# The norm ahead of a state-space layer done by trios and scaled through TensorE, with its modulation group run at the end of the mixture before it

**Profile.** How to read it: one execution, slowest core, us unless ns; L and a number is a source line. 1 busy time by engine, 2 the same in 40 slices (tenths; PEclk the granted TensorE clock), 3 DMA queues, 4 the chain that set the end, 5 groups by cost and what they waited for, 6 DMA issues and landing times. The chain is left out here.

```text
span 3996.5 us, 60016 instructions
## 1 busy us (share of the span) xinstructions
PE 3549.3 (89%) x23179; PEld 3030.6 (76%) x23179; DVE 1468.9 (37%) x2300; ACT 1215.8 (30%) x1975; POOL 1206.8 (30%) x771
## 2 busy tenths in 40 slices
PE   6999999776999999977999997798897499999996
PEld 3588888664899999966989994466454499999995
DVE  2256565526211111115004447887442611111222
ACT  2134444412222233224212220365222123322232
POOL 0100000100444555532110015797000045555542
PEclk8999999996999999988999998899998599999998
DMA  7110000036888888754222237854532478878885
GB/s 298 49 37 7 10 9 7 38 126 260 292 295 294 295 291 282 276 191 150 81 72 73 78 118 288 306 195 162 198 147 104 168 256 292 283 276 285 295 291 194
DMA packets 336636, 735.80 MB, mean 184 GB/s; under 512 B 24733, under 2 KB 82546, under 8 KB 317746
## 3 DMA queue, kind: packets, MB, share of 16 engines
q1 hardware_dynamic: 300160, 630.60, 43.4%
q0 software_dynamic: 25504, 73.15, 6.3%
q10 hardware_dynamic: 10898, 31.07, 2.0%
HBM read 635.78 MB, written 98.99 MB: 184 GB/s over the span
## 5 line engine op out<-in xcount | busy, mean ns | idle before, releaser
L1579 POOL TENSOR_TENSOR moe_wd_lo<-moe_wd,moe_wd_hi 128x2048 fp32r<-128x2048 f32 x128 | 576.1, 4538 | 17.2 <-ACT moe_wd_hi L1677 16.5
L1638 PE MATMUL banks<-moe_xT,mix_wg 128*128 128x144 f32 x4096 | 522.7, 288 | 3.3 <-ACT moe_xT L1671 3.3
L1638 PEld LDWEIGHTS banks<-moe_xT,mix_wg 128*128 128x128 f32 x4096 | 515.2, 192 | 6.8 <-issue 4.1
L1638 PE MATMUL banks<-moe_xT,mix_wu 128*128 128x144 f32 x4096 | 517.5, 286 | 0.0
L1638 PEld LDWEIGHTS banks<-moe_xT,mix_wu 128*128 128x128 f32 x4096 | 508.2, 190 | 0.0
L1737 DVE TENSOR_TENSOR moe_hid_p<-moe_sg,banks 128x96 f32<-128x96 f32 (+1 forms) x96 | 23.4, 244 | 882.8 <-ACT moe_sg L1693 882.8
L1569 POOL DMA_INDIRECT res<-moe_sg,moe_id_s x32 | 52.0, 1625 | 706.1 <-DVE moe_sg L1755 706.1
L1677 ACT CAST moe_wd_hi<-moe_wd 128x2048 fp32r<-128x2048 f32 x128 | 236.5, 1896 | 33.7 <-DMA moe_wd<-in_moe_w_down 33.4
L99 PE MATMUL banks<-moe_wd_hi,moe_hid_hi 128*128 128x512 f32 x512 | 205.8, 402 | 0.0
L100 PE MATMUL banks<-moe_wd_lo,moe_hid_hi 128*128 128x512 f32 x512 | 202.5, 396 | 0.0
L101 PE MATMUL banks<-moe_wd_hi,moe_hid_lo 128*128 128x512 f32 x512 | 202.5, 395 | 0.0
(11 more groups left out here) (437 smaller groups left out, 7406.0 us busy)
## 6 DMA issues: line engine op xcount, KB each, us to landing
mix_wg<-in_moe_w_gate SPq DMA_DIRECT2D x64, 2048.0 KB, 8.0
mix_wu<-in_moe_w_up SPq DMA_DIRECT2D x64, 2048.0 KB, 12.9
moe_wd<-in_moe_w_down SPq DMA_DIRECT2D x64, 2048.0 KB, 18.1
d_hin<-states_h ACTq DMA_DIRECT2D x18, 1024.0 KB, 8.8
ssd_hin<-d_hin SPq DMA_DIRECT2D x18, 1024.0 KB, 7.9
topk_m_w<-in_w_mod SPq DMA_DIRECT2D x16, 1024.0 KB, 8.6
wo_whole<-in_w_mod SPq DMA_DIRECT2D x12, 1024.0 KB, 7.6
room<-d_xs SPq DMA_DIRECT2D x10, 1024.0 KB, 9.3
```

What stands on the lines that cost most here:

```text
L1579: pool.tensor_tensor(wd_lo[:, half, ks], wd[:, half, ks], wd_hi[:, half, ks].bitcast(F32), ALU.subtract).then_inc(dlo_ok, 1)
L1638: last = pe.matmul(PS[:, bank, CAP * (f - a):CAP * (f - a + 1)], w[:, f // 4, k, P * (f % 4):P * (f % 4) + P], xT[:, k, :], start=(k == 0) ...
```

**Old kernel.**

- time, median of 3 (lowest to highest): 3994.99 us (3993.58 to 3995.36)
- span of the profiled execution: 3996.5 us
- PE busy, share of the span: 3549.3 us, 89%
- PEld busy: 3030.6 us, 76%
- DVE busy: 1468.9 us, 37%
- ACT busy: 1215.8 us, 30%
- POOL busy: 1206.8 us, 30%
- DMA: 735.80 MB, mean 184 GB/s

**Computes.**

```python
def rms_norm(x, g):
    xf = x.astype(jnp.float32)
    y = xf * lax.rsqrt(jnp.mean(xf * xf, axis=-1, keepdims=True) + EPS)
    return (y * g.astype(jnp.float32)).astype(x.dtype)

def modulation(cond, w_mod, b_mod):
    m = jax.nn.silu(cond) @ w_mod + b_mod
    return jnp.split(m, N_MOD, axis=-1)
...
    for l in range(DEPTH):
        sh1p, sc1p, g1p, sh2p, sc2p, g2p = modulation(c_ctx, w_mod[l], b_mod[l])
        sh1s, sc1s, g1s, sh2s, sc2s, g2s = modulation(c[:, None, :], w_mod[l], b_mod[l])
        hp = rms_norm(xp, norm1_g[l]) * (1.0 + sc1p) + sh1p
        hs = rms_norm(xs, norm1_g[l]) * (1.0 + sc1s) + sh1s
...
            op, h_f, h_b = bidir_mamba2(hp, zero, zero, *ssm)
            os_, _, _ = bidir_mamba2(hs, state_ssm[:, j, 0], state_ssm[:, j, 1], *ssm)
...
        xp = xp + g1p * op
        xs = xs + g1s * os_
        moe = (moe_w_router[l], moe_w_gate[l], moe_w_up[l], moe_w_down[l])
        xp = xp + g2p * expert_choice_moe(rms_norm(xp, norm2_g[l]) * (1.0 + sc2p) + sh2p, *moe)
        xs = xs + g2s * expert_choice_moe(rms_norm(xs, norm2_g[l]) * (1.0 + sc2s) + sh2s, *moe)
```

**Modification.**

- The old `norm` is split in two functions. `norm_router` is the old code for the norms ahead of the mixtures, with nothing else altered. `norm_split` is new, for the norm ahead of the state-space layer.
- In `norm_split` the squares, the square root and the reciprocal are taken for each trio of blocks. VectorE multiplies the identity by the reciprocals, which gives a 128x128 diagonal matrix for each block. TensorE multiplies the raw block by this matrix, which transposes and scales it at once; the scaled copy of the block is gone. The rounding to `h_hi` moves from ScalarE to GpSimd, and the subtraction for `h_lo` from GpSimd to VectorE. The loops are unrolled.
- The third modulation group of layer 1 leaves the norm's stage. It runs behind the last expert of the first mixture; its eight loads go to the parts of the gate and up weights' buffers that the last expert has read.
- In both mixtures the prompt rows are added to the residual ahead of the sample rows.

```diff
--- before.py
+++ after.py
@@ -148,24 +148,26 @@
     R = 4
     ROWS, COLS = 7, 6
 
-    def __init__(self, st, g, io, l, groups, ring=4, room=None):
+    def __init__(self, st, g, io, l, groups, ring=4, room=()):
 
         self.g, self.io, self.l, self.groups, self.R = g, io, l, groups, ring
-        n_room = room.shape[1] if room is not None else 0
-        own = st.sb("m_w", [P, ring - n_room, 4, 512])
-        self.w = [room[:, i] for i in range(n_room)] + [own[:, i] for i in range(ring - n_room)]
+        own = st.sb("m_w", [P, ring - len(room), 4, 512]) if ring > len(room) else None
+        self.w = list(room) + [own[:, i] for i in range(ring - len(room))]
         self.row = st.sb("m_row", [P, 512])
         self.w_in = [st.sem(f"m_w_in{i}") for i in range(ring)]
         self.row_mm, self.row_ok = st.sem("m_row_mm"), st.sem("m_row_ok")
         self.col_mm, self.col_ok, self.done = st.sem("m_col_mm"), st.sem("m_col_ok"), st.sem("m_done")
 
+    def load(self, sp, n):
+        i, k = self.groups[n // KD], n % KD
+        sp.dma_start(self.w[n % self.R].rearrange("p u n -> p (u n)"),
+                     self.io["w_mod"][self.l, P * k:P * k + P, 2048 * i:2048 * i + 2048]).then_inc(self.w_in[n % self.R], 16)
+
     def sync(self, sp):
         for n in range(KD * len(self.groups)):
-            i, k = self.groups[n // KD], n % KD
             if n >= self.R:
                 sp.wait_ge(self.row_mm, n - self.R + 1)
-            sp.dma_start(self.w[n % self.R].rearrange("p u n -> p (u n)"),
-                         self.io["w_mod"][self.l, P * k:P * k + P, 2048 * i:2048 * i + 2048]).then_inc(self.w_in[n % self.R], 16)
+            self.load(sp, n)
 
     def tensor(self, pe, at, k0=0, k1=KD):
 
@@ -238,7 +240,7 @@
         x_in = [st.sem(f"x_in{i}") for i in range(3)]
         sq, ms, rt, rs, xn_ok = st.sem("sq"), st.sem("ms"), st.sem("rt"), st.sem("rs"), st.sem("xn_ok")
         turned, ev_a, ev_d = st.sem("turned"), st.sem("ev_a"), st.sem("ev_d")
-        mod = Modulation(st, g, io, 0, [0, 1], room=room)
+        mod = Modulation(st, g, io, 0, [0, 1], room=[room[:, i] for i in range(2)])
         PS = g.PS
 
         def out_cols(i, u):
...
+def norm_split(nc, g, io, layer, hT, q):
+    h_hi, h_lo = hT
+    KV = KD // 2
+    ACT_K = KD - KV
+    with Stage(nc, f"norm{layer}0") as st:
+        x = q.norm_x
+        junk = st.sb("junk", [P, D])
+        ssq = st.sb("ssq", [P, NB])
+        root = st.sb("root", [P, NB])
+        rstd = st.sb("rstd", [P, NB])
+        scale = st.sb("scale", [P, NB, P])
+        hs = st.sb("hs", [P, 3, KD, P])
+        x_in = [st.sem(f"x_in{i}") for i in range(3)]
+        sq, ms, rt, rs, sc_ok = st.sem("sq"), st.sem("ms"), st.sem("rt"), st.sem("rs"), st.sem("sc_ok")
+        mm, ev_a, ev_d = st.sem("mm"), st.sem("ev_a"), st.sem("ev_d")
+        hi_ok, lo_ok = st.sem("hi_ok"), st.sem("lo_ok")
+        PS = g.PS
+        def trio(t, i):
+            return t[:, 3 * i:3 * i + 3]
+        def cols(b):
+            return slice(P * b, P * b + P)
+        def gain(k, b):
+            return g.gain[:, layer, 0, k, b:b + 1]
+        def shift(k, b):
+            return g.shift[:, layer, 0, k, b:b + 1]
+        def turned(b, k):
+            return PS[:, 2 * (b % 3) + k // 4, P * (k % 4):P * (k % 4) + P]
+        with nc.Block(no_gpsimd_drain=True) as block:
+            @block.sync
+            def _(sp):
+                for i in range(3):
+                    sp.dma_start(x[:, 3 * i:3 * i + 3], g.res.rearrange("(b p) d -> p b d", p=P)[:, 3 * i:3 * i + 3]
+                                 ).then_inc(x_in[i], 16)
+                sp.dma_start(q.z_wdt, io["ssm_w_in"][0].rearrange("(k p) n -> p k n", p=P)[:, :, DI + CONV:IN_DIM]
+                             ).then_inc(q.z_wdt_in, 16)
+            @block.scalar
+            def _(act):
+                def squares(i):
+                    act.wait_ge(x_in[i], 16)
+                    for b in range(3 * i, 3 * i + 3):
+                        if b:
+                            act.wait_ge(sq, b)
+                        act.activation(junk[:], x[:, b], ACT.Square, accum_out=ssq[:, b:b + 1]).then_inc(sq, 1)
+                    act.wait_ge(ms, i + 1)
+                    act.activation(trio(root, i), trio(ssq, i), ACT.Sqrt).then_inc(rt, 1)
+                def evacuate(b):
+                    act.wait_ge(mm, 2 * b + 2)
+                    if b >= 3:
+                        act.wait_ge(lo_ok, b - 2)
+                    for k in range(KV, KD):
+                        act.activation(hs[:, b % 3, k], turned(b, k), ACT.Identity, scale=gain(k, b), bias=shift(k, b)).then_inc(ev_a, 1)
+                squares(0)
+                squares(1)
+                for b in range(NB):
+                    if b == 2:
+                        squares(2)
+                    evacuate(b)
+            @block.gpsimd
+            def _(pool):
+                for b in range(NB):
+                    pool.wait_ge(ev_a, ACT_K * b + ACT_K)
+                    pool.wait_ge(ev_d, KV * b + KV)
+                    pool.tensor_copy(h_hi[:, :, cols(b)], hs[:, b % 3]).then_inc(hi_ok, 1)
+            @block.vector
+            def _(dve):
+                def scales(i):
+                    dve.wait_ge(sq, 3 * i + 3)
+                    dve.tensor_scalar(trio(ssq, i), trio(ssq, i), 1.0 / D, EPS, ALU.mult, ALU.add).then_inc(ms, 1)
+                    dve.wait_ge(rt, i + 1)
+                    dve.reciprocal(trio(rstd, i), trio(root, i)).then_inc(rs, 1)
+                    dve.wait_ge(rs, i + 1)
+                    for b in range(3 * i, 3 * i + 3):
+                        dve.tensor_scalar(scale[:, b], g.ident[:], rstd[:, b:b + 1], None, ALU.mult).then_inc(sc_ok, 1)
+                def evacuate(b):
+                    dve.wait_ge(mm, 2 * b + 1)
+                    if b >= 3:
+                        dve.wait_ge(lo_ok, b - 2)
+                    for k in range(KV):
+                        dve.tensor_scalar(hs[:, b % 3, k], turned(b, k), gain(k, b), shift(k, b), ALU.mult, ALU.add).then_inc(ev_d, 1)
+                def rest(b):
+                    dve.wait_ge(hi_ok, b + 1)
+                    dve.tensor_tensor(h_lo[:, :, cols(b)], hs[:, b % 3], h_hi[:, :, cols(b)].bitcast(F32), ALU.subtract).then_inc(lo_ok, 1)
+                scales(0)
+                scales(1)
+                evacuate(0)
+                for b in range(NB):
+                    if b == 1:
+                        scales(2)
+                    if b + 1 < NB:
+                        evacuate(b + 1)
+                    rest(b)
+            @block.tensor
+            def _(pe):
+                for b in range(NB):
+                    pe.wait_ge(sc_ok, b + 1)
+                    if b >= 3:
+                        pe.wait_ge(ev_a, ACT_K * (b - 2))
+                        pe.wait_ge(ev_d, KV * (b - 2))
+                    for k in range(KD):
+                        last = pe.matmul(turned(b, k), x[:, b, P * k:P * k + P], scale[:, b], start=True, stop=True)
+                        if k % 4 == 3:
+                            last.then_inc(mm, 1)
...
@@ -606,7 +675,7 @@
         kc_ok, fold, k2_ok, lat_ok = st.sem("kc_ok"), st.sem("fold"), st.sem("k2_ok"), st.sem("lat_ok")
         tp, cache_ok, out_ok, stored = st.sem("tp"), st.sem("cache_ok"), st.sem("out_ok"), st.sem("stored")
         hi_ok, lo_ok = st.sem("hi_ok"), st.sem("lo_ok")
-        mod = Modulation(st, g, io, 0, [2], room=m.wo_whole)
+        mod = Modulation(st, g, io, 0, [2], room=[m.wo_whole[:, i] for i in range(2)])
         PS = g.PS
         NM = KQ + KKV
 
@@ -1511,6 +1580,10 @@
         ys_ok, yp_ok = st.sem("ys_ok"), st.sem("yp_ok")
         clear, g2_in, g2_mm, g2_ok = st.sem("clear"), st.sem("g2_in"), st.sem("g2_mm"), st.sem("g2_ok")
         PS = g.PS
+        mod = None
+        if layer + 1 < DEPTH:
+            room = [w[:, half, 4 * a:4 * a + 4] for half in range(2) for w in (wg, wu) for a in range(2)]
+            mod = Modulation(st, g, io, layer + 1, [2], ring=KD, room=room)
         TRIOS = [(0, 3), (3, 6), (6, 8)]
         normed_p = g.normed.rearrange("t (k p) -> (t k) p", p=P)
         res_p = g.res.rearrange("t (k p) -> (t k) p", p=P)
@@ -1545,6 +1618,14 @@
                         sp.wait_ge(p_mm, e)
                         sp.wait_ge(dlo_ok, 4 * e - 2 + 2 * half)
                         load_down(e, half)
+                if mod:
+
+                    for n in range(KD):
+                        if n == 0:
+                            sp.wait_ge(half_gu, NE)
+                        if n == 4:
+                            sp.wait_ge(gu_mm, 3 * NE)
+                        mod.load(sp, n)
 
             @block.gpsimd
             def _(pool):
@@ -1565,12 +1646,12 @@
                     pool.tensor_copy(id_s[:, 1:2], g.row_s[:, bass.ds(e, 1)]).then_inc(id_ok, 1)
                     pool.tensor_copy(id_p[:, 1:2], g.row_p[:, bass.ds(e, 1)]).then_inc(id_ok, 1)
```

(137 more changed lines are left out.)

**Predicted.** The change was taken to act in one serial stretch, the first mixture's end and the following norm, where TensorE mostly waits. The terms 2.3 - 12.5 - 0.5 gave -10.7 us, so 3984.3 us, range 3980 to 3989.

**Outcome.** The kernel needs nearly the same time, 0.38% less.

The changed kernel takes 3981.4 us (3979.24 to 3982.31), against 3994.99 us before. The ratio is 0.9962, with a 95% interval of 0.9951 to 0.9974, so 10 to 20 us less. It is faster. The profiled execution after has a span of 3980.0 us against 3996.5.

The account below looks back on a forecast made before the run.

Parts of the forecast that it names:

- the sum: Whole kernel: 2.3 us more in the first mixture's end, 12.5 less in the norm, 0.5 less in the second mixture's end.
- the norm's new length: Norm ahead of the state-space layer, from its loads to the next stage's: 49 us instead of 61.5, 12.5 us less.
- the second part: In that norm, from the first trio's landing until the third trio's scales exist: some 19.5 us.
- the third part: In that norm, VectorE sets the pace: 2.75 us a block for seven blocks, last cast and subtraction, 20.5 us in all.
- the modulation's wait behind the blocks: In that norm's stage, a wait said to be gone, counted within the 12.5 us gain without its own size.
- The mixture's end: First mixture's end: the moved group's eight k steps add 7.3 us of products; the norm's loads go out 2.3 us later.
- Prompt rows first: Second mixture's end: adding prompt rows ahead of sample rows gains perhaps 0.5 us, a guess.
- The strongest way to the other side: In the norm, GpSimd's unpriced cast takes 5.5 us a block and sets the pace; kernel at 4007 us; slower 0.03.

**Why the prediction had the direction right and the size too small.**

The forecast was faster, at 3984.3 us, 10.7 us less than before; 3981.4 us was measured, and by the ratio it is 10 to 20 us less. The median lies in the forecast range of 3980 to 3989 us; the ratio times 3994.99 us gives 3979.8 us, just under it. The changed stretch itself, from the first mixture's last product to the load of the stage behind the norm, is 16.6 us shorter in the traces, where the sum had 10.2 us for it.

**Main cause.** The stage of the norm ahead of the state-space layer fell from 61.5 to 44.2 us, and read by the phases of the traces 13.0 of these 17.35 us are an earlier first product of TensorE on a block: it starts 5.6 us after the first three blocks have landed, and before it was 18.6 us. Two things held it back, one behind the other, and both had to go. With the modulation left in the stage the new norm started its first product after 19.5 us, since that product stands behind four of the modulation's eight steps in TensorE's program and the fourth of their loads arrived late; the stage took 57.7 us. With the old norm and the modulation moved, the first product started after 14.4 us, since nine squares and one root stand ahead of it; the stage took 57.0 us. Each part alone gave 3.8 to 4.6 us, together 17.35. The new norm without its trios, but with all else, started after 13.5 us and took 48.7 us. So an earlier start is not a gain of the same size: there 7.9 us of start were worth 4.6 us of stage, as the way from the first product to the end was 3.2 us shorter.

**The step that failed: the norm's new length, put at 49 us, measured 44.2.** The way of the work was as forecast, its parts were put too long: 7.5 us until the first three blocks have landed, measured 6.8; 19.5 us from there until the third trio's scales exist, measured 17.5 (1795.93 to 1813.44); 20.5 us from there to the last remainder, measured 19.0; 1.4 us to the next load, measured 0.8. All four were high, 4.7 us in sum.
- In the second part the nine squares took 10.5 us, against 10.8 forecast. What is left, the roots with a table load of 1.28 us, two evacuations and TensorE's start, took 7.0 us where the prediction left 8.7. It had TensorE "first at half clock" without saying for how long. The granted clock was 0.51 of full speed until 1805.3, which is the first block, and 1.00 from 1806 to 1812; ScalarE began the second block's evacuation at 1807.17, after a wait of only 0.30 us. How much of the 1.7 us that makes stays open, as the prediction has one price for all of these.
- In the third part the pace was put at 2.75 us a block, with 1.3 us for the subtraction; the subtraction took 1.21 us, and the blocks came every 2.41 us, 2.4 us less over seven blocks. Against that, the last cast and subtraction had only 1.25 us left in the sum and took 2.2 us (1830.31 to 1832.47).
- The prediction names the modulation's wait behind the blocks as a part of the gain. In the kernel before, that was worth next to nothing: the group's last operation ended at 1843.80, the last remainder at 1843.65. What counted stood ahead of the blocks, where the fourth step's product ran at 1808.79 and the first block's right behind it; the prediction does not name that hold.

The group's last operation in the kernel before:

```profile
1842.72 1.08 DVE L217 SCALAR_TENSOR_TENSOR gain<-modc,vcol 128x8 f32<-128x8 f32 x2
```

**The mixture's end was put 2.3 us longer; it took 0.8 us more (10.32 against 9.55).** The forecast's own terms, 7.3 us of products behind 1774.0 and 4.1 us to the next load, give 1785.4 us, 1.8 us more than before; the other 0.5 us stood without a term. The eight steps' products took 7.1 us. The chain behind them was taken from the old norm, where it needed 4.1 us from the copy to the next load; here it needed 3.3 us, as the two operations on the gain took 0.30 us in place of 1.08. That the group's loads would cost nothing held: no product waited for one. With the new norm and the prompt rows first but without the group, the mixture's end took 8.90 us, so the group costs 1.4 us there; in the norm's stage the same group cost the new norm 13.6 us (57.75 against 44.19).

**Prompt rows first was given 0.5 us in the second mixture's end.** From the last operation of VectorE to the final norm's load it took 9.42 to 9.83 us in the six traces with the prompt rows first (9.83 in the changed kernel), and 10.24 and 9.89 us in the two with the sample rows first (the kernel before, and the changed kernel with that order alone put back). That is less than the guess where only the order differs, 0.06 us, and too few traces to say more. In the first mixture's end it can save 0.65 us (9.55 to 8.90 us, with the modulation not behind it), but behind the moved modulation nothing of that is left (10.31 us with the old order, 10.32 with the new).

**The strongest way to the other side, GpSimd's cast of a block to `h_hi` at 5.5 us and a time of 4007 us, did not come:** the cast took 1.04 us alone, 1.90 us when VectorE's subtraction was under way. The scaling on VectorE that the change takes away had been dearer than it looked. These groups are of the kernel before, in the norm's stage (busy us, mean ns of one, idle time before):

```profile
L547 POOL TENSOR_TENSOR h_lo<-norm_hs,h_hi 128x1024 f32 x9 | 22.3, 2482 | 42.2 <-ACT h_hi L479 42.2
L506 DVE TENSOR_SCALAR norm_xn<-room,norm_rstd 128x1024 f32 x9 | 16.9, 1932 | 0.4 <-DVE norm_rstd L498 0.4
```

Two rows of that kernel's timeline are the first and the second three scalings:

```profile
1804.48 2.08 DVE L506 TENSOR_SCALAR norm_xn<-room,norm_rstd 128x1024 f32 x3 [0.38 <-DVE norm_rstd L498]
...
1814.90 7.46 DVE L506 TENSOR_SCALAR norm_xn<-room,norm_rstd 128x1024 f32 x3
```

The first three scalings took 2.08 us together with GpSimd idle, and the next three 7.46 us with GpSimd subtracting; at the first rate all nine are 6.2 us, not 16.9. The Trainium skill, page "SBUF — State Buffer", section "Who interferes with whom", says that such operations of VectorE and GpSimd can exclude each other for a whole instruction, since they share a pair of ports. The trace agrees, by these 7.46 against 2.08 us. What this slow scaling cost the stage is not shown; TensorE's products waited for it 2.0 us in all. With only the rounding and the remainder back on ScalarE and GpSimd, waits by block and no scaling on VectorE, the new norm took 47.5 us; with waits by trio on top 52.8 us, so the waits by block are worth 5.3 us.

What stays open: the part of the diagonal matrix by itself (the new norm with the blocks scaled on VectorE) was not tried. The three parts that were, 4.6 us for the trios, 3.3 for the sharing between the engines and 5.3 for the waits by block, add up to 13.2 us, where the old norm against the new one, both with the modulation moved, makes 12.8 us (56.98 against 44.19). As such parts need not add up, this leaves the matrix open and does not price it at nothing.

**What the whole time can show.** Of the 16.5 us between the two profiled spans, 17.35 lie in the norm's stage; the rest nearly cancels, and most of it lies in code that was not altered: 1.8 us more before the norm ahead of the first mixture, 3.1 us more in that norm, 3.0 us less in the one ahead of the second. The stage times are the sharper measure here, as they were within 0.3 us of each other in the two kernels with the same norm (44.19 and 44.43 us).

**What to carry to other kernels.**

When two things stand ahead of the first product of a stage, taking away one of them shows little and both together much: read from the timeline which is the second to end, and add up the start and the pace apart. Work that an in-order engine does for a later stage belongs where least is waiting behind it: here it cost 1.4 us in the end of the stage before and 13.6 us ahead of the new norm's blocks. A preparation in thirds brings the start forward, but check where the later thirds stand in each engine's program: here 3.2 of the 7.9 us of earlier start were lost on the way, with the last trio's squares between the second and the third block's evacuations on ScalarE.

**What the runs showed of the hardware.**

**A norm that was not altered has two lengths.** The norm ahead of the first mixture took 61.0 to 61.1 us in three of the eight traces and 64.2 us in the other five; the one ahead of the second took 59.9 to 60.4 us in four and 63.0 to 63.2 us in four. Neither goes with what a kernel changed, as far as one trace of each can show. These are stretches of that first norm, one line of the kernel before and one of the kernel after, aligned to the norm's start (PE, PEld, DVE, ACT, POOL busy us, then the granted clock, DMA share, GB/s):

```profile
908.00:920.00 12.00, 12.00 (x88) 12.00 (x87) 7.63 (x20) 5.87 (x17) 0.00 (x0) 0.78 0.66 264
```

```profile
909.80:921.80 12.00, 12.00 (x73) 12.00 (x72) 6.37 (x16) 4.51 (x12) 0.00 (x0) 0.64 0.66 264
```

TensorE was busy all the time in both, but the granted clock was 0.78 of full speed in one and 0.64 in the other, so 88 instructions against 73 went through. The Trainium skill, page "TensorE: Matmul & The Clock Gate", section "What's actually happening", says that the number of products done at the slow clock varies from run to run of one kernel; these two lengths are in line with that, though no run here shows what decides between them. With two such norms 3 us of the whole time hang on each, and the kernel before ranged from 3987.96 to 4000.25 us in the runs beside the first experiments.

**The order of two small DMA issues moved 53 us of VectorE's busy time, and made the kernel no faster.** A group of the mixtures, first in the kernel with the sample rows first (else as changed), then in the changed kernel:

```profile
L1817 DVE TENSOR_TENSOR moe_hid_lo<-moe_sg,moe_hid_hi 128x384 fp32r<-128x384 f32 x64 | 94.8, 1481 | 0.0
```

```profile
L1817 DVE TENSOR_TENSOR moe_hid_lo<-moe_sg,moe_hid_hi 128x384 fp32r<-128x384 f32 x64 | 41.7, 652 | 0.0
```

With the sample rows first, GpSimd begins its four subtractions of an expert about 2 us later, and VectorE's subtraction runs into the last of them. In the kernel before one such meeting reads:

```profile
1701.41 4.52 POOL L1579 TENSOR_TENSOR moe_wd_lo<-moe_wd,moe_wd_hi 128x2048 fp32r<-128x2048 f32 x1
...
1703.79 2.56 DVE L1731 TENSOR_TENSOR moe_hid_lo<-moe_sg,moe_hid_hi 128x384 fp32r<-128x384 f32 x1
```

VectorE's operation takes 0.55 us elsewhere; here it ends at 1706.35, 0.4 us after GpSimd's at 1705.93. The trace shows nothing that waits for it, so the 53 us of busy time that went away (94.8 - 41.7) did not shorten the kernel: busy time of an engine can be time in which it was kept out.
